# Moving a strided read: from the operations that write an expert's rows to the turns that read them

## The diff under test

The weighing of the rows (`weigh_rows`), the product of the inner values and its copy for experts with more rows than their share write in plain order. The six places on TensorE that take those rows or inner values as the stationary operand take every eighth or fourth column instead of 128 neighbouring ones. Results and the number of instructions stay as they were.

```diff
@@ -876,8 +876,7 @@
             with g.Fori(0, EXTRA) as i:
                 with g.If(n_over > i):
                     g.wait_ge(s["act"], 5 * i + 3)
-                    nc.gpsimd.tensor_tensor(hid[:].rearrange("q (k p) -> q k p", k=KE), by_slice(sil[:], KE),
-                                            by_slice(rows[0:CAP, 0, 0:DE], KE), ALU.mult).then_inc(s["hid"], 1)
+                    nc.gpsimd.tensor_tensor(hid[:], sil[:], rows[0:CAP, 0, 0:DE], ALU.mult).then_inc(s["hid"], 1)
             if l:
                 g.wait_ge(rt_dst, 3)
                 g.wait_ge(w_used, M_MOE[1] + 3 * NE - 5)
@@ -910,8 +909,7 @@
             if t == 0:
                 v.wait_ge(ld_gain, 32 + 16 * l)
             v.wait_ge(h_mixed, TILES * l + t + 1)
-            nc.vector.tensor_tensor(rows[:, t].rearrange("q (k p) -> q k p", k=KD), by_slice(h[:, t], KD), by_slice(gain[:], KD),
-                                    ALU.mult).then_inc(rt_xn, 1)
+            nc.vector.tensor_tensor(rows[:, t], h[:, t], gain[:], ALU.mult).then_inc(rt_xn, 1)
 
         def route_vector(v, l):
             inverse_of_roots(v)
@@ -1035,7 +1033,7 @@
                 pe.wait_ge(rt_xn, TILES * l + t + 1)
                 for k in range(KD):
                     last = nc.tensor.transpose(ps[:, ROW_BANK[l][t] + k // 4, (k % 4) * P:(k % 4 + 1) * P],
-                                               rows[:, t, k * P:(k + 1) * P], ident)
+                                               by_slice(rows[:, t], KD)[:, k], ident)
                 last.then_inc(rt_xT, 1)
 
             def logits(t):
@@ -1196,8 +1194,7 @@
                 moe_split_l(v, l, *([3, 0, 3] if is_first(e) else [3 * e + 2, 2, 5 if par else 2]))
                 v.wait_ge(w_used, M_MOE[l] + (2 if is_first(e) else 3 * e + 1))
                 v.wait_ge(silu_done, E0 + e + 1)
-                nc.vector.tensor_tensor(hid[:].rearrange("q (k p) -> q k p", k=KE), by_slice(sil[:], KE), by_slice(ps[0:CAP, BB], KE),
-                                        ALU.mult).then_inc(hid_done, 1)
+                nc.vector.tensor_tensor(hid[:], sil[:], ps[0:CAP, BB], ALU.mult).then_inc(hid_done, 1)
                 if is_last(e):
                     return
                 x_low(e + 1, 1 - par)
@@ -1274,7 +1271,7 @@
                 at_least(pe, xl_ready, E0 + e)
                 for k in range(KD):
                     last = nc.tensor.transpose(ps[:, BX + k // 4, (k % 4) * CAP:(k % 4 + 1) * CAP],
-                                               rows[0:CAP, par, k * P:(k + 1) * P], ident[0:CAP, 0:CAP])
+                                               by_slice(rows[0:CAP, par], KD)[:, k], ident[0:CAP, 0:CAP])
                 last.then_inc(xT_done, 1)
 
             def product_x(e, par, j, hi, r, bank):
@@ -1287,7 +1284,7 @@
                 pe.wait_ge(hid_done, E0 + e + 1)
                 at_least(pe, hl_ready, E0 + e)
                 for k in range(KE):
-                    last = nc.tensor.transpose(ps[:, BH, k * CAP:(k + 1) * CAP], hid[:, k * P:(k + 1) * P],
+                    last = nc.tensor.transpose(ps[:, BH, k * CAP:(k + 1) * CAP], by_slice(hid[:], KE)[:, k],
                                                ident[0:CAP, 0:CAP])
                 last.then_inc(hT_done, 1)
 
@@ -1304,7 +1301,7 @@
                 at_least(pe, xl_ready, E0 + e)
                 for k in range(KD):
                     for t in range(TILES):
-                        last = nc.tensor.matmul(ps[:, BX + k // 4, (k % 4) * CAP:(k % 4 + 1) * CAP], rows[:, t, k * P:(k + 1) * P],
+                        last = nc.tensor.matmul(ps[:, BX + k // 4, (k % 4) * CAP:(k % 4 + 1) * CAP], by_slice(rows[:, t], KD)[:, k],
                                                 hot[:, e, t], start=t == 0, stop=t == TILES - 1)
                 last.then_inc(xT_done, 1)
 
@@ -1374,7 +1371,7 @@
                     pe.wait_ge(s["st"], 16 * i + 16)
                     for k in range(KD):
                         last = nc.tensor.transpose(ps[:, BY + k // 4, (k % 4) * CAP:(k % 4 + 1) * CAP],
-                                                   rows[0:CAP, 0, k * P:(k + 1) * P], ident[0:CAP, 0:CAP])
+                                                   by_slice(rows[0:CAP, 0], KD)[:, k], ident[0:CAP, 0:CAP])
                     last.then_inc(s["pe"], 1)
                     pe.wait_ge(s["act"], 5 * i + 1)
                     pe.wait_ge(s["w"], 48 * i + 48)
@@ -1385,7 +1382,7 @@
                     last.then_inc(s["pe"], 1)
                     pe.wait_ge(s["hid"], i + 1)
                     for k in range(KE):
-                        last = nc.tensor.transpose(ps[:, BY, k * CAP:(k + 1) * CAP], hid[:, k * P:(k + 1) * P],
+                        last = nc.tensor.transpose(ps[:, BY, k * CAP:(k + 1) * CAP], by_slice(hid[:], KE)[:, k],
                                                    ident[0:CAP, 0:CAP])
                     last.then_inc(s["pe"], 1)
                     pe.wait_ge(s["act"], 5 * i + 4)
```

## What the kernel has to compute

```python
xn = rms_norm(h, norm_ffn)                      # (tokens, 1024)
gates = top-2 experts within the best group     # routing from xn @ w_group, xn @ w_expert
for e in range(16):
    hdn = silu(xn @ w1[e]) * (xn @ w3[e])       # (tokens, 512)
    y = y + gates[:, e:e + 1] * (hdn @ w2[e])   # (tokens, 1024)
h = h + y
```

## Baseline

| what | before |
|---|---|
| time, median of 3 runs (lowest to highest) | 1135.64 us (1133.21 to 1136.66) |
| profiled execution: its own time, its span | 1134.98 us, 1133.3 us |
| TensorE products, busy | 1063.2 us (94%) |
| TensorE weight loads, busy | 770.8 us (68%) |
| VectorE, busy | 780.7 us (69%) |
| ScalarE, busy | 594.1 us (52%) |
| GpSimd, busy | 84.9 us (7%) |
| chain that ended last, shares | TensorE 84%, VectorE 8%, ScalarE 4%, DMA 2%, issue 2% |

### Profiler output for the unedited kernel

How to read it: one execution, slowest core, us unless ns; L and a number is a source line. 1 busy time by engine, 2 the same in 40 slices (tenths; PEclk the granted TensorE clock), 3 DMA queues, 4 the chain that set the end, 5 groups by cost and what they waited for, 6 DMA issues and landing times.

```text
span 1133.3 us, 13594 instructions
## 1 busy us (share of the span) xinstructions
PE 1063.2 (94%) x5197; PEld 770.8 (68%) x5197; DVE 780.7 (69%) x629; ACT 594.1 (52%) x462; POOL 84.9 (7%) x109
## 2 busy tenths in 40 slices
PE   5999999998999999999698977889999999999997
PEld 4889998786666666666486736776776666666664
DVE  4447564468689889898154455364778988888986
ACT  6236433253677777776232324134436777777770
POOL 5000000004000000000210200000030000000022
PEclk9999999998999999999799988698899999999999
DMA  9444442947899999994650103003578999999954
GB/s 352 141 150 149 141 149 75 374 164 281 327 373 400 388 386 402 389 399 184 224 188 1 39 1 149 1 0 153 219 270 327 374 387 383 396 398 389 404 192 164
DMA packets 44916, 279.88 MB, mean 247 GB/s; under 512 B 6392, under 2 KB 10904, under 8 KB 32184
## 3 DMA queue, kind: packets, MB, share of 16 engines
q1 hardware_dynamic: 33136, 240.21, 54.9%
q0 software_dynamic: 9216, 30.20, 7.8%
q10 hardware_dynamic: 2520, 8.85, 2.0%
HBM read 260.91 MB, written 18.50 MB: 247 GB/s over the span
## 4 chain that ended last, share of the span: by engine, by line
PE 84%; DVE 8%; ACT 4%; DMA 2%; issue 2%; ACTq 0%; SPq 0%; DVEq 0%
PE ps L188 30%; PE ps L194 15%; PE ps L526 4%; PE ps L580 4%; PE ps L623 3%; PE ps L1966 3%; PE ps L1940 3%; PE ps L586 2%; PE ps L534 2%; PE ps L630 1%; PE ps L1307 1%; PE ps L1923 1%; PE ps L1276 1%; DVE moe_wl L1084 1%; PE ps L1988 1%
## 5 line engine op out<-in xcount | busy, mean ns | idle before, releaser
L1084 DVE TENSOR_TENSOR raw_lo<-raw,moe_wh 128x4096 fp32r<-128x4096 f32 x48 | 212.4, 4425 | 44.0 <-ACT moe_wh L1079 43.9
L1084 DVE TENSOR_TENSOR moe_wl<-moe_raw,moe_wh 128x4096 fp32r<-128x4096 f32 x48 | 212.3, 4425 | 34.0 <-ACT moe_wh L1079 33.8
L188 PE MATMUL ps<-moe_wh,moe_xh 128*72 128x512 f32 x512 | 204.6, 400 | 5.1 <-DVE moe_xl L1179 4.8
L188 PE MATMUL ps<-moe_wh,moe_xl 128*72 128x512 f32 x512 | 202.6, 396 | 0.0
L1079 ACT ACTIVATE moe_wh<-raw 128x4096 fp32r<-128x4096 f32 x48 | 173.8, 3621 | 9.3 <-PE ps L2117 5.1
L1079 ACT ACTIVATE moe_wh<-moe_raw 128x4096 fp32r<-128x4096 f32 x48 | 173.7, 3620 | 3.8 <-DMA moe_raw<-in_moe_w_dram 3.8
L188 PEld LDWEIGHTS ps<-moe_wh,moe_xh 128*72 128x72 f32 x512 | 73.2, 143 | 49.5 <-DVE moe_xl L1179 5.8
L188 PEld LDWEIGHTS ps<-moe_wh,moe_xl 128*72 128x72 f32 x512 | 73.1, 143 | 43.2 <-issue 0.9
L328 DVE TENSOR_TENSOR raw_lo<-raw,gm_wh 128x4096 fp32r<-128x4096 f32 x12 | 53.1, 4426 | 70.2 <-ACT gm_wh L322 67.8
L188 PE MATMUL ps<-moe_wh,moe_hTh 128*72 128x512 f32 x256 | 81.9, 401 | 4.0 <-DVE moe_hTl L1184 3.3
L188 PE MATMUL ps<-moe_wh,moe_hTl 128*72 128x512 f32 x256 | 80.7, 397 | 0.0
(11 more groups left out here) (391 smaller groups left out, 1653.5 us busy)
## 6 DMA issues: line engine op xcount, KB each, us to landing
raw<-in_moe_w_dram SPq DMA_DIRECT2D x48, 2048.0 KB, 11.2
moe_raw<-in_moe_w_dram SPq DMA_DIRECT2D x48, 2048.0 KB, 11.3
raw<-in_gm_w_in_dram SPq DMA_DIRECT2D x7, 2048.0 KB, 8.1
moe_yrows<-moe_rows ACTq DMA_DIRECT2D x30, 288.0 KB
raw<-in_gm_w_out_dram SPq DMA_DIRECT2D x4, 2048.0 KB, 7.7
moe_rows<-moe_xrows POOLq DMA_DIRECT2D x28, 288.0 KB, 9.7
raw<-in_gm_w_in_dram SPq DMA_DIRECT2D x2, 1024.0 KB, 10.7
at_cache<-in_cache_ckv_dram SPq DMA_DIRECT2D x2, 1024.0 KB, 13.3
```

Source lines behind the costliest of these rows:

```text
L188: nc.tensor.matmul(out[c], x(t, k), wh[:, k, c * 512:c * 512 + 512], start=start and k == 0 and x is xh, stop=False)
L1084: nc.vector.tensor_tensor(w_lo[slot], w_raw[slot], w_hi[hi][:].bitcast(F32), ALU.subtract).then_inc(wl_ready, 1)
```

## Measured

Slower: a run takes 3.4% more time than it did.

The changed kernel takes 1173.15 us (median of 4 runs, 1171.49 to 1174.55) against 1134.43 us before (median of 4): 1.0343 times as long, 95% interval 1.0312 to 1.0373, that is 38.7 us more. The profiled execution took 1173.82 us, its span is 1172.1 us (before: 1133.3 us, so 38.8 us more).

A forecast was written before the change was run, and what follows sets the result against it. The prediction took TensorE to bound the kernel where the change acts. Experts' turns 16.5 us plus gathers and turns ahead of the routing 5 us, less VectorE's 1.6 us, gave +20 us: 1155 us, range 1133 to 1180.

The forecast's parts named there:

- TensorE bounds the kernel in the expert loop: Expert loop: the chain of waits is nothing but TensorE, so time added to a turn lengthens the run; VectorE is off this path.
- VectorE saves about 18 us and the run gets 1 to 2 us of it: Weighing of rows and inner product: VectorE saves 0.9 us six times and 0.4 us 32 times; 1 to 2 us come back.
- a turn goes from 64 to 111 ns: Experts' 224 and 128 turns: strided weight loads add 47 ns to each of 352, 16.5 us.
- the slower pace of the gathers and of the turns ahead of the routing would hide most of it, 5 us: Four gathers and 48 turns ahead of the routing: their slower pace may hide most of the stride's cost, leaving 5 us.
- +20 us forecast: Whole kernel: 16.5 us for experts' turns plus 5 us for gathers and turns ahead of the routing, less VectorE's 1.6 us.
- VectorE's 1.6 us: VectorE's saving on the path, from the weighing and the inner product: 1.6 us taken off in the sum.
- the range: Whole kernel: forecast time between 1133 and 1180 us.
- the likeliest case: Whole kernel: 1155 us predicted; chance of slower 0.67.
- a weight load might take strided columns at full pace (1134 us): TensorE's weight loads, strongest way to the other side: no stride cost, only VectorE's saving on the path left, about 1134 us.

## Review

### Why the prediction was right in direction and short in size

The main cause: TensorE's weight loads take longer when their columns are not neighbours, which slowed a turn (a transposition on TensorE) from 64 to 105 ns and an instruction of the gathers from 116 to 244 ns, and TensorE is what the run waits for. With the four gathers alone put back to neighbouring columns the kernel took 1147.67 us, 25.5 us less than with the whole change. It is not the clock: it fell from 1.00 to 0.50 inside each strided gather, but the loads of the first went every 237 ns before it fell and every 238 ns behind. By the chain of waits the gathers lost 24.1 us and the turns of rows and inner values 14.7 us, together 38.8 us, and the profiled span grew by 38.8 us. Other terms of 1 to 2 us up and down cancel, so the agreement to a tenth is luck.

- That TensorE bounds the kernel in the expert loop, so that time added to a turn lengthens the run: right. The loop's step grew by 0.53 us, the turns in it by 0.50 us, and the products between them kept their length.
- That VectorE saves about 18 us and the run gets 1 to 2 us of it: right, as far as the runs tell. VectorE's busy time fell by 17.1 us; with strided reads and writes given back to VectorE alone in the changed kernel the run took 1175.58 us (1173.93 to 1176.46) in the place of 1173.15 us (1171.49 to 1174.55).
- That a turn goes from 64 to 111 ns, priced by VectorE's strided against plain reads, 16.5 us in all: right in mechanism and nearly in size, 105 ns and 14.7 us. The likeness to VectorE was a guess that the trace of before could not support, so that it came out near is in part luck; a turn measured behind the kernel's end, with the other engines idle, went at 66 ns from neighbouring columns and at 117 to 119 ns with a step.
- That the slower pace of the gathers and of the turns ahead of the routing would hide most of it, 5 us: this is the term that was mis-sized. It was 24 us. The turns ahead of the routing hid nearly all of it: they went at 111 ns already, 0.89 us for eight, with 128 columns moving where an expert's turn has 72, and took 0.90 us while their load grew from 143 to 196 ns. The gathers hid nothing: an instruction of theirs took 116 ns (5.59 us over 48) and with the stride 244 ns (11.70 us over 48). The trace of before could have told: a gather's products with 72 columns moving took 116 ns, and the routing's products with only 20 moving took no less, 1.96 us for 16 or 122 ns each, so the moving operand was not what set their pace, and the load was the likeliest to do so. A slow pace could hide a longer load here only where something other than the load made it slow.
- Sum: +20 us forecast, 38.7 us measured. The experts' turns were 1.8 us too high, the gathers and the turns ahead of the routing 19 us too low; VectorE's 1.6 us, taken off in the forecast, cannot be made out among the measured terms. The 1173.15 us lie within the range, 18 us above the likeliest case.
- That a weight load might take strided columns at full pace (1134 us): did not come true. No turn with a step of 2 to 8 elements ran at the pace of step 1. Only float32 products at half the clock did, and at step 2 alone: 213 ns as at step 1, against 233 and 238 ns at steps 4 and 8.
- The Trainium skill, "SBUF — State Buffer", section "Door 1: The DMA port swizzle", states that each access that crosses to a new 16-byte line pays a penalty, and gives 4 float32 as the stride that is free. For weight loads the step of 8 agrees with the first half (a turn 119 ns against 66 ns); the second differs from the measurement of the turns, since a step of 2 elements, two to a line, took 218 ns a load against 142 ns, about as much as a step of 3 (214 ns). The measurement decides.

What stays open: an instruction of the float32 gather lost a factor of 2.1 (116 to 244 ns) and a turn 1.6 to 1.8 (64 to 105 ns in series of eight, 66 to 117 ns alone). Whether that is the plain load of a turn being hidden in part by its 72 moving columns was not tried, and no run shows why a load with a stride is slower.

### What to carry to other kernels

The permutation was free on neither engine: ask which engine pays for the strided read, and give it to the one with time to spare. Here VectorE read with the stride for about 18 us that cost the run 2 us or so, and TensorE pays 38.8 us for the same permutation, since it repeats it in every turn and is the engine that the run waits for. Before a cost is put down as hidden, compare two rows of the same engine with different moving lengths: what keeps its pace when the moving operand gets shorter (here 116 ns with 72 columns, 122 ns with 20) is not bound by it, and a longer load may show in full.

### What the runs showed of the hardware that was not expected

- The weight load of a turn has two levels and hardly a slope between steps 2 and 8: about 142 ns a load at step 1, 211 to 219 ns at steps 2 and 3 at full clock, 225 ns or so at 4 and 8 at half.
- The strided load does not follow TensorE's clock: the gather's went every 237 ns at 2.4 GHz and every 238 ns at 1.2 GHz. From neighbouring columns the pace went from 116 ns (the gathers before) to 213 ns (products of the same shape, measured behind the kernel's end) where the clock was half, and that of fp32r products with 512 moving columns from 231 to about 426 ns. So the stride of 8 costs a factor of two at 2.4 GHz and 12% at 1.2 GHz.
- The granted clock fell to 0.50 inside each strided gather although the profile shows TensorE busy without a gap there; in the first, which began at 251.82 us, it was 1.00 up to 255 us and 0.50 from 256 us on. Inside these gathers the lower clock cost nothing, as the pace shows; behind them it did, as with the 16 products behind the last of them, which took 5.74 us in the place of 3.92 us; but with the gathers alone put back these still took 5.49 us, so that part is not the stride's doing alone.
